# Routing, halved splits and reordered products in a two-layer convolution, attention and expert trunk

## The diff under test

The router product is turned: the weights (padded to 32 columns) are stationary, the tokens move, and four column groups of the array take two products each; VectorE copies the result and a small matmul turns it and sums the four groups. `keep_clock` runs of 36 become 4 and 24. The group offsets enter by a matmul instead of three VectorE operations. The ScalarE casts and the VectorE subtractions that split the tokens move behind the scores and the picks. The gather starts with its first `pick`. Job gates use two fast parts, and VectorE copies them. The products of a `w2` chunk and of the output projections alternate between banks, and the last product counts the chunk as used. The last scatter takes high parts first. The overflow flag is read ahead of it. The last chunk split ahead of an MoE is split in halves. The convolution's norm works in units of 1, 1, 2, 2, 2 tiles, and the first tap products on TensorE come after tile 4 instead of 3. The router weights' load waits for a GpSimd clear.

```diff
+    def split_hi_in_halves(self, act, n):
+        act.wait_ge(self.landed[n % RAWS], 16 * (n // RAWS + 1))
+        act.wait_ge(self.used, n - PARTS + 1)
+        x, a, b = n % PARTS, slice(0, CHUNK // 2), slice(CHUNK // 2, CHUNK)
+        self.nc.scalar.copy(self.M.hi[:, x, a], self.M.raw[:, n % RAWS, a]).then_inc(self.half, 1)
+        self.nc.scalar.copy(self.M.hi[:, x, b], self.M.raw[:, n % RAWS, b]).then_inc(self.hi, self.counted(n))
+
+    def split_lo_in_halves(self, eng, n, halves):
+        x, a, b = n % PARTS, slice(0, CHUNK // 2), slice(CHUNK // 2, CHUNK)
+        eng.wait_ge(self.half, halves)
+        eng.tensor_tensor(self.M.lo[:, x, a], self.M.raw[:, n % RAWS, a], self.M.hi[:, x, a], ALU.subtract)
+        eng.wait_ge(self.hi, n + 1)
+        eng.tensor_tensor(self.M.lo[:, x, b], self.M.raw[:, n % RAWS, b], self.M.hi[:, x, b], ALU.subtract).then_inc(
             self.lo, self.counted(n))
...
+Y_UNITS = ((0, 1), (1, 2), (2, 4), (4, 6), (6, 8))
...
-            for p in range(KC // 2):
-                cs = slice(2 * p, 2 * p + 2)
-                act.wait_ge(s_z, 2 * p + 2)
+            for i, (first, end) in enumerate(Y_UNITS):
+                cs = slice(first, end)
+                act.wait_ge(s_z, end)
                 a.activation(SQ[:, cs], SQ[:, cs], ACT.Silu).then_inc(s_y, 1)
-                act.wait_ge(s_y, p + 1)
+                act.wait_ge(s_y, i + 1)
                 a.copy(M.yT[0][:, cs], SQ[:, cs]).then_inc(s_yh, 1)
             load_sqrt_table(nc, M)
-            for i in range(NC - 1, NC + PRE_HI):
+            for i in range(NC - 1, NC + PRE_HI - 1):
                 st.split_hi(act, i)
+            st.split_hi_in_halves(act, NC + PRE_HI - 1)
...
-                if c == 3:
+                if c == 4:
                     tap_products(1)
...
+    def gather(part, c, k):
+        return pe.matmul(M.ps[:, k, 0:n], M.hpart[part][:, c, k * P:(k + 1) * P], M.pick[:, c, 0:n],
+                         start=(part == 0 and c == 0), stop=(part == 1 and c == TC - 1))
+
+    for c in range(TC):
+        pe.wait_ge(s.pick, c + 1)
+        pe.wait_ge(s.h_hi, c + 1)
         for k in range(KC):
-            for c in range(TC):
-                mm = pe.matmul(M.ps[:, k, 0:n], M.hpart[part][:, c, k * P:(k + 1) * P], M.pick[:, c, 0:n],
-                               start=(part == 0 and c == 0), stop=(part == 1 and c == TC - 1))
-            if part == 1:
-                mm.then_inc(s.gather, 1)
+            gather(0, c, k)
+    pe.wait_ge(s.h_lo, TC)
+    for k in range(KC):
+        for c in range(TC):
+            mm = gather(1, c, k)
+        mm.then_inc(s.gather, 1)
...
-            mm = pe.matmul(M.ps[:, SPARE, j * (EPG + 1):(j + 1) * (EPG + 1)],
-                           M.pick[:, c, j * P:(j + 1) * P].bitcast(F32), M.g4r[:, c], start=(c == 0),
-                           stop=(c == TC - 1))
+            mm = pe.matmul(M.ps[:, SPARE, 2 * j * (EPG + 1):2 * (j + 1) * (EPG + 1)], M.pick[:, c, j * P:(j + 1) * P],
+                           M.g4h[:, c].rearrange("p x e -> p (x e)"), start=(c == 0), stop=(c == TC - 1))
     mm.then_inc(s.jg, 1)
 
 
-def act_job_gates(nc, act, M, X):
-    act.wait_ge(X.s.jg, 1)
-    n = X.jobs * (EPG + 1)
-    nc.scalar.copy(M.jgate[:, 0:X.jobs], M.ps[:, SPARE, 0:n].rearrange("p (j e) -> p j e", j=X.jobs)
-                   ).then_inc(X.s.jge, 1)
-    act.wait_ge(X.s.jge, 1)
+def dve_job_gates(nc, dve, M, X):
+    dve.wait_ge(X.s.jg, 1)
+    both_parts = M.ps[:, SPARE, 0:2 * X.jobs * (EPG + 1)].rearrange("p (j x e) -> p j x e", j=X.jobs, x=2)
+    nc.vector.tensor_copy(M.jgate[:, 0:X.jobs], both_parts[:, :, 0]).then_inc(X.s.jge, 1)
+    dve.wait_ge(X.s.jge, 1)
+    nc.vector.tensor_tensor(M.jgate[:, 0:X.jobs], M.jgate[:, 0:X.jobs], both_parts[:, :, 1], ALU.add
+                            ).then_inc(X.s.jge, 1)
+    dve.wait_ge(X.s.jge, 2)
...
-            steps = [(k, n) for k in range(2) for n in range(2)]
+            steps = [(k, i, n) for k in range(2) for i in range(3) for n in range(2)]
             if end and x == 1:
-                steps = [(k, n) for n in range(2) for k in range(2)]
-            for k, n in steps:
-                mm = mm3(pe, M.ps[:, Y_BANK + n, :], [t[:, e % 2, 2 * x + k] for t in M.gut],
-                         [t[:, k, n * 512:(n + 1) * 512] for t in w], first and x == 0 and k == 0,
-                         end and x == 1 and k == 1)
-                if end and x == 1 and k == 1:
+                steps = [(k, i, n) for n in range(2) for k in range(2) for i in range(3)]
+            for k, i, n in steps:
+                a, b = ((0, 0), (0, 1), (1, 0))[i]
+                mm = pe.matmul(M.ps[:, Y_BANK + n, :], M.gut[a][:, e % 2, 2 * x + k], w[b][:, k, n * BANK:(n + 1) * BANK],
+                               start=(first and x == 0 and k == 0 and i == 0),
+                               stop=(end and x == 1 and k == 1 and i == 2))
+                if end and x == 1 and n == 0 and k == 1 and i == 2:
                     mm.then_inc(s.y, 1)
-            if end and x == 1:
-                pe.wait_ge(s.y, 2 * (e // EPG) + 2)
-                pe.sem_inc(st.used, 1)
-            else:
-                mm.then_inc(st.used, 1)
+            mm.then_inc(st.used, 1)
...
+    n = None
+    if overflow is not None:
+        pe.wait_ge(overflow, 1)
+        n = pe.value_load(M.ovf[0:1, 0:1], min_val=0, max_val=1)
     pe_scatter(pe, M, X, X.jobs - 1, X.jobs)
+    return n
...
+    for half in range(2):
+        units = [(i, c) for i, (c, h) in enumerate(SCATTER) if h == half]
+        for part, ready in ((0, s.y_hi), (1, s.y_lo)):
+            pe.wait_ge(ready, 2 * (end - 1) + half + 1)
+            for i, c in units:
+                mm = scatter(i, c, half, end - 1, part)
+                if part == 1:
+                    mm.then_inc(s.scat, 1)
...
-            for k in range(KC):
-                if k < 4:
-                    pe.wait_ge(s_hTa, k + 1)
-                else:
-                    pe.wait_ge(s_hTd, k - 3)
-                for c in range(TC):
-                    mm = pe.matmul(M.ps[:, LOGITS + c, 0:EXPERTS], M.hT[:, k, c * P:(c + 1) * P], M.rw[:, k],
-                                   start=(k == 0), stop=(k == KC - 1))
-                    if k == KC - 1:
-                        mm.then_inc(s_logits, 1)
-            keep_clock(pe, M, SPARE, 36)
+            for i in range(KC):
+                k = 4 * (i % 2) + i // 2
+                pe.wait_ge(s_hTa if k < 4 else s_hTd, i // 2 + 1)
+                j = i % 4
+                mm = pe.matmul(M.ps[LGROUP * j:LGROUP * (j + 1), LOGITS, 0:SEQ], M.rw[:, k], M.hT[:, k],
+                               start=(i < 4), stop=(i >= 4))
+            mm.then_inc(s_parts, 1)
+            keep_clock(pe, M, SPARE, 4)
+            for c in range(TC):
+                pe.wait_ge(s_logT, c + 1)
+                pe.matmul(M.ps[:, LOGITS + 1, c * 64:c * 64 + EXPERTS], M.logT[:, c * P:(c + 1) * P], M.stack[:, 0:EXPERTS],
+                          start=True, stop=True).then_inc(s_logits, 1)
+            keep_clock(pe, M, SPARE, 24)
+            pe.matmul(B[:, 0:CG], M.onesb[:], M.group_offsets(), start=True, stop=False, skip_group_check=True)
             pe.wait_ge(s_gm, 1)
-            pe.matmul(B[:, 0:4], M.beforeb[:], gmb[:, 0], start=True, stop=True)
-            pe.matmul(B[:, 4:8], M.onesb[:], gmb[:, 0], start=True, stop=False)
-            pe.matmul(B[:, 4:8], M.beforeb[:], gmb[:, 1], start=False, stop=True)
+            pe.matmul(B[:, 0:4], M.beforeb[:], gmb[:, 0], start=False, stop=True, skip_group_check=True)
+            pe.matmul(B[:, 4:8], M.onesb[:], gmb[:, 0], start=False, stop=False, skip_group_check=True)
+            pe.matmul(B[:, 4:8], M.beforeb[:], gmb[:, 1], start=False, stop=True, skip_group_check=True)
             for c in range(TC):
                 mm = pe.matmul(M.ps[:, LOGITS, 64:68], M.onesb[:], gmb[:, c], start=(c == 0), stop=(c == TC - 1))
             mm.then_inc(s_rank, 1)
             keep_clock(pe, M, SPARE, 18)
             pe.wait_ge(s_counts, 1)
             pe_gather(pe, M, X)
-            pe_experts(pe, M, X)
-            pe.wait_ge(s_ovf, 1)
-            n = pe.value_load(M.ovf[0:1, 0:1], min_val=0, max_val=1)
+            n = pe_experts(pe, M, X, s_ovf)
...
-            a.copy(M.hpart[0][:, 0], M.h[:, 0]).then_inc(s.h_hi, 1)
+            act.wait_ge(s_logits, TC)
             for c in range(TC):
-                act.wait_ge(s_logits, c + 1)
-                a.activation(score[:, c], M.ps[:, LOGITS + c, 0:EXPERTS], ACT.Sigmoid, scale=M.stat[:, 6 + c:7 + c]
-                             ).then_inc(s_score, 1)
-            a.copy(M.hpart[0][:, 1], M.h[:, 1]).then_inc(s.h_hi, 1)
-            st.split_hi(act, base + PRE_HI)
+                a.activation(score[:, c], M.ps[:, LOGITS + 1, c * 64:c * 64 + EXPERTS], ACT.Sigmoid,
+                             scale=M.stat[:, 6 + c:7 + c]).then_inc(s_score, 1)
+            for c in range(TC):
```

(181 more changed lines are left out.)

## The computation

```python
def conformer_conv(h, w_in, dw, dw_bias, conv_norm, w_out):
    a, b = jnp.split(h @ w_in, 2, axis=-1)
    u = a * jax.nn.sigmoid(b)
    u = lax.conv_general_dilated(u, dw[:, None, :], ...) + dw_bias   # 31 causal taps, depthwise
    u = jax.nn.silu(rmsnorm(u, conv_norm))
    return u @ w_out

def moe_ffn(h, router_w, router_bias, w1, w3, w2):
    scores = jax.nn.sigmoid(hf @ router_w)
    biased = scores + router_bias
    grp_score = lax.top_k(biased.reshape(-1, 4, 4), 2)[0].sum(-1)
    g_sel = jnp.argmax(grp_score, axis=-1)
    _, top_idx = lax.top_k(jnp.where(in_grp(g_sel), biased, -jnp.inf), 2)
    top_w = jnp.take_along_axis(scores, top_idx, axis=-1)
    gate = scatter(top_idx, top_w / top_w.sum(-1, keepdims=True))
    for e in range(16):
        out = out + gate[:, e:e + 1] * ((jax.nn.silu(hf @ w1[e]) * (hf @ w3[e])) @ w2[e])
```

## Where the time went without the edit

| what | us |
|---|---|
| median of 3 runs | 925.41 (922.6 to 925.7) |
| the profiled execution | 923.74, span 921.7 |
| PE busy | 874.9 (95%) |
| DVE busy | 734.5 (80%) |
| ACT busy | 573.7 (62%) |
| one `lo` split (L217, DVE) | 2.290 |
| one `hi` split (L211, ACT) | 1.914 |
| granted TensorE clock, mean | 0.978 |
| PE waits for its own product ahead of L162, expert products, both MoE | 1.9 |

### Its profile

How to read it: one execution, slowest core, us unless ns; L and a number is a source line. 1 busy time by engine, 2 the same in 40 slices (tenths; PEclk the granted TensorE clock), 3 DMA queues, 4 the chain that set the end, 5 groups by cost and what they waited for, 6 DMA issues and landing times. The chain is left out here.

```text
span 921.7 us, 12086 instructions
## 1 busy us (share of the span) xinstructions
PE 874.9 (95%) x4872; PEld 731.6 (79%) x4872; DVE 734.5 (80%) x780; ACT 573.7 (62%) x551; POOL 11.4 (1%) x31
## 2 busy tenths in 40 slices
PE   5989799999999999998999889899999999999997
PEld 5977588888888888886888678788888888888885
DVE  3869757888988988984876766758888989989884
ACT  5324546777777777773735733456777777777771
POOL 4000000000000000000000000000000000000000
PEclk8899998999999999999999998999999999999999
DMA  7966241999999999994675200131999999999971
GB/s 231 300 202 196 76 137 47 320 387 375 356 379 368 368 385 359 384 383 180 183 228 183 92 1 1 47 137 47 354 358 386 377 375 376 362 355 387 372 265 48
DMA packets 109823, 238.84 MB, mean 259 GB/s; under 512 B 6650, under 2 KB 19100, under 8 KB 109762
## 3 DMA queue, kind: packets, MB, share of 16 engines
q1 hardware_dynamic: 109648, 237.82, 72.6%
q10 hardware_dynamic: 114, 0.18, 0.1%
HBM read 235.15 MB, written 1.78 MB: 257 GB/s over the span
## 5 line engine op out<-in xcount | busy, mean ns | idle before, releaser
L217 DVE TENSOR_TENSOR lo<-raw,hi 128x2048 fp32r<-128x2048 f32 x218 | 498.9, 2290 | 90.6 <-ACT hi L211 87.3
L211 ACT CAST hi<-raw 128x2048 fp32r<-128x2048 f32 x218 | 417.2, 1914 | 171.3 <-PE ps L164 160.3
L162 PE MATMUL ps<-hi,moe_xg_hi 128*128 128x512 f32 x512 | 203.4, 397 | 1.9 <-PE ps L164 1.9
L164 PE MATMUL ps<-hi,moe_xg_lo 128*128 128x512 f32 x512 | 200.0, 391 | 0.0
L163 PE MATMUL ps<-lo,moe_xg_hi 128*128 128x512 f32 x512 | 199.6, 390 | 0.0
L162 PEld LDWEIGHTS ps<-hi,moe_xg_hi 128*128 128x128 f32 x512 | 96.2, 188 | 23.5 <-DVE moe_gu L1003 4.2
L164 PEld LDWEIGHTS ps<-hi,moe_xg_lo 128*128 128x128 f32 x512 | 96.1, 188 | 20.5
L163 PEld LDWEIGHTS ps<-lo,moe_xg_hi 128*128 128x128 f32 x512 | 96.3, 188 | 18.9
L162 PE MATMUL ps<-hi,moe_gut_hi 128*128 128x512 f32 x256 | 99.7, 389 | 0.0
L163 PE MATMUL ps<-lo,moe_gut_hi 128*128 128x512 f32 x256 | 99.7, 389 | 0.0
L164 PE MATMUL ps<-hi,moe_gut_lo 128*128 128x512 f32 x256 | 99.7, 389 | 0.0
(11 more groups left out here) (315 smaller groups left out, 1057.6 us busy)
## 6 DMA issues: line engine op xcount, KB each, us to landing
raw<-in_moe_w SPq DMA_DIRECT2D x192, 1024.0 KB, 7.2
raw<-in_a_w_in SPq DMA_DIRECT2D x8, 1024.0 KB, 9.2
raw<-in_w_kv SPq DMA_DIRECT2D x6, 1024.0 KB, 6.5
raw<-in_a_w_out SPq DMA_DIRECT2D x4, 1024.0 KB, 7.5
raw<-in_b_w_in SPq DMA_DIRECT2D x4, 1024.0 KB, 5.4
raw<-in_b_w_out SPq DMA_DIRECT2D x4, 1024.0 KB, 5.7
conv_arena<-scratch SPq DMA_DIRECT2D x15, 142.0 KB, 2.9
h<-in_x SPq DMA_DIRECT2D x2, 512.0 KB, 6.6
```

Source lines behind the costliest of these rows:

```text
L162: pe.matmul(out, x[0], w[0], start=start, stop=False)
L164: return pe.matmul(out, x[1], w[0], start=False, stop=stop)
L211: self.nc.scalar.copy(self.M.hi[:, n % PARTS], self.M.raw[:, n % RAWS]).then_inc(self.hi, self.counted(n))
L217: eng.tensor_tensor(self.M.lo[:, x], self.M.raw[:, n % RAWS], self.M.hi[:, x], ALU.subtract).then_inc(self.lo, self.counted(n))
```

## Timing with the edit

The kernel now needs 1.6% less time.

The changed kernel takes 908.61 us (908.09 to 911.8), the kernel before 924.0 us (921.71 to 925.7, with one more run than in the table above). The ratio is 0.9842, 95% interval 0.9826 to 0.9859: 15.4 us less. Forecast were 913.8 us, from a start of 925.41. The kernel before was measured again beside each group of experiments (923.32 us, in the last group 924.63); the ratios there are against these.

What follows compares the result with a forecast made beforehand. TensorE, busy 95% of the span, was taken to bound the kernel, with gains only between products. Terms 4.2 (routing less give-back) + 1.1 + 1.5 + 1.6 + 1.6 + 0.8 + 0.8 = 11.6 us gave 913.8 us, range 908 to 920.

Steps and rivals of the forecast that it cites:

- the first tap products: Convolution: TensorE's 3.2 us wait for a shifted copy goes, but VectorE's taps set the stage's end; 1.5 us counted.
- Routing: Router logits in both MoE: turned logits and a shorter clock run bring the gather about 3 us earlier each, 6 in sum.
- Give-back behind the routing: Gates after the routing: more VectorE work ahead of them and a later third weight split; 0.9 us taken off per layer.
- TensorE's waits for its own product: End of each product group: TensorE no longer waits for its own product; 1.6 of 1.9 us gained.
- Norm units of one tile: Convolution's norm: the first unit is half as large, taking some 1.1 us off a wait of 3.4 us.
- Halved last split: Last split: halving it frees VectorE about 0.8 us earlier for the residual sums, twice, 1.6 us.
- Last scatter and early flag: High parts first in the last scatter, 0.4 us twice; early flag read shortens first-MoE-to-attention wait and the end, 0.8 together.
- The strongest way to end slower: Both MoE: VectorE delays the third split, clock falls with fewer clock-keeping matmuls; 3 us lost each, 930 us; slower: chance 0.03.

## Afterwards

### Why the prediction was right, and where its sum was off

The forecast was 913.8 us, range 908 to 920; the median is 908.61. Sign and range held, but the range's lower end only by 0.6 us. The sum was 11.6 us against 15.4 measured, 3.8 short; the rest of the difference is the start, 925.4 in the forecast and 924.0 here. The main causes of the 15.4 us are the tap products moved one tile later (4.8 us by themselves), the routing (6.5 in both MoE) and the waits of TensorE for its own product (3.5), together with four smaller terms (3.4 in sum) and less a loss of 3.4 at the start of attention that was not forecast. By the forecast's terms:

- **The term that was mis-sized most: the first tap products.** The step said that TensorE's 3.2 us wait for a shifted copy goes, but that VectorE's taps set the end of the convolution, so 1.5 us were counted. With that one move alone the kernel took 918.52 us, 4.8 us less; with it undone in the changed kernel it took 913.21 us, 4.6 us more. VectorE does set the end of that stage. But it had itself been idle for 4.5 us, waiting for a product queued on TensorE behind the wait and the tap products, and that wait went. The rows of the engine that sets the end had to be read for its own waits.
- **Routing, forecast 3 us in each MoE.** From the first transposes to the gather it was 12.53 and 11.42 us and is 8.71 in both: 3.82 and 2.71 us. With the old form of the logits put back it was 10.19, so 1.48 us each are the turned product; the rest, 2.34 and 1.23 us, lies in the shorter clock-keeping run, the earlier pick and the clock, which in this stretch was 0.73 and 0.85 and is now 1.00. Part of it is the clock alone: with only the tap products moved, and the routing as before, the first of these stretches ran at 0.85 and took 11.20 us instead of 12.53. That is 1.33 us without any edit to the routing. No run separates the others.
- **Give-back behind the routing, forecast 0.9 us in each MoE: it didn't come.** From the gather to the turned picks it is 26.23 us against 26.15. The gates do come late for TensorE, by 0.35 us, but their matmuls are 0.8 us shorter.
- **TensorE's waits for its own product, forecast 1.6 us, measured 3.5.** From the transposes of the picks to the last expert product the first MoE gained 1.74 us, and from the gather to the last expert product the second gained 1.80. Each of the three waits in a stretch shows 0.3 us of idle time in the kernel before. But start to start it took 0.69 us (232.50 to 233.19) where 0.23 is the rule, and the next step 0.31, so each cost about 0.54 us. This was read from the traces and not run by itself. The step in the kernel before:

```profile
232.50 0.39 PE L164 MATMUL ps<-hi,moe_gut_lo 128*128 128x512 f32 x1
233.19 0.47 PE L162 MATMUL ps<-hi,moe_xg_hi 128*128 128x512 f32 x1 [0.30 <-PE ps L164]
233.50 0.40 PE L163 MATMUL ps<-lo,moe_xg_hi 128*128 128x512 f32 x1
```

- **Norm units of one tile, forecast 1.1 us**: 0.99 from the last squares to the first output product. **Halved last split, forecast 0.8 us twice**: 0.61 in the stretch ahead of the first MoE, which also holds the reordered output products; TensorE's wait ahead of the second fell by 0.3 us. **Last scatter and early flag, forecast 1.6 us together**: 1.25 between first MoE and attention and 0.59 at the end.
- **Not forecast: a loss of 3.4 us at the start of attention.** A hole of 2.2 us appeared among the transposes there, and TensorE ran at half the clock (0.50) behind it. With eight more or eight fewer unneeded matmuls at the very start of the program it was gone, and the kernel took 905.39 us (901.62 to 907.08) and 905.76 us (903.08 to 913.56). It cancels about what the turned logits gain: with the old logits in the changed kernel there is no hole, and it took 908.67 us. A packet of the instruction queue runs inside the hole; that TensorE waits for instructions there fits the traces and is not shown.
- **The strongest way to end slower, a lower clock from fewer clock-keeping matmuls**, didn't come about: in the routing the granted clock rose, from 0.73 and 0.85 to 1.00.

The sum with measured terms: 5.4 + 1.0 + 0.6 + 3.8 + 1.7 + 1.3 - 3.4 + 2.7 + 1.8 + 0.6, less 0.1 and 0.3 for two small losses, is 15.1 us. Measured were 15.4.

### What to carry to other kernels

When one engine's wait is removed, look at what the engine that ends the stage was itself waiting for: if its idle time lay behind that wait, the stage gets back the whole of it and not the part above the other engine's work. A wait for an engine's own pipelined product costs more than the idle time shown (here 0.54 against 0.30 us); count it from start to start. And when a change takes out instructions and the time doesn't follow, compare the traces stage by stage, beyond the place of the change: a hole named "issue" behind a jump can hide 3 us of gain, and a few unneeded instructions in an early wait can tell whether it is one of position; the packets of the instruction queue are the next thing to look at.

### What the runs showed of the hardware

- Four products on the four column groups of the array ran at once. The 16 instructions of the logits, 256 columns each, took 1.12 us in all; four instructions of 256 columns over the whole array took 1.13 us in the kernel before (the second row). The Trainium skill ("TensorEngine Tiling (Array Packing)", section "Key Properties") says that tiles work independently of each other, and the trace agrees.

```profile
127.93 1.12 PE L1193 MATMUL ps<-moe_hT,rw 128*32 128x256 f32 x16
```
```profile
84.39 1.13 PE L712 MATMUL ps<-conv_arena,ones 128*128 128x256 f32 x4
```

- The clock differs between builds and executions in stretches of the same work. From the first attention product to the second MoE's transposes the traces have 169.75 us (mean clock 0.99), 172.2 to 173.0 (0.97 to 0.98) and, in the changed kernel's profiled execution, 176.37 (0.95). First that one, then the kernel with eight fewer early matmuls:

```profile
432.35:608.72 176.37, 164.07 (x995) 139.42 (x992) 117.56 (x229) 81.88 (x149) 0.95 (x1) 0.95 0.32 103
```
```profile
430.30:600.05 169.75, 157.92 (x995) 134.03 (x993) 119.73 (x236) 83.57 (x150) 0.95 (x1) 0.99 0.34 113
```

  The kernel with the taps moved alone ran 102 to 108 us at 0.52, so that only 2.4 of its 5.3 us were left at the first MoE's transposes; 1.3 came back in the routing behind them. A single trace of one kernel can thus be off by 3 us in a stage that no edit touches.
- A hole of 2.1 to 2.2 us in TensorE's stream came and went with 16 instructions more or fewer 400 us ahead of it. In both traces that have it a 16 KB packet of the instruction queue runs inside it, and TensorE goes on 1.30 and 1.47 us after the packet's end.
